# A delta-rule recurrence in 64-token sub-chunks, with the solves made ahead of the state

### Which function is being tuned?

```python
# (1, 1024, 1024) f32; 8 recurrent heads of 64, 8 query heads, 2 kv heads
def rwkv7_time_mix(p, ...):
    p = p + (prev - p) * mu                              # prev: the token before
    r, k, v, wd, ad, gd = jnp.split(p, ...)
    w = -jax.nn.softplus(-(w0 + jnp.tanh(wd) @ w_up)) - 0.5
    decay = jnp.exp(-jnp.exp(w))                         # = exp(-exp(-0.5) * sigmoid(w0 + ..))
    a = jax.nn.sigmoid(a0 + ad @ a_up)
    g = jax.nn.sigmoid(gd) @ g_up
    kk = normalized(k * k_k)
    k = k * (1.0 + (a - 1.0) * k_a)
    def step(S, inp):                                    # S: (H, 64, 64), over all tokens
        sa = jnp.einsum('bhvk,bhk->bhv', S, -kk_t)
        S = S * w_t + sa[..., None] * (kk_t * a_t) + v_t[..., None] * k_t
        return S, jnp.einsum('bhvk,bhk->bhv', S, r_t)
    ...                                                  # group norm, bonus, gate
h = rmsnorm(x); proj = h @ w_in                          # one input projection
mix = concat(rwkv7_time_mix(..), swa_sink_attention(..)) # window of 128, ALiBi, sinks
x = x + mix @ w_out
x = x + (silu(gate) * up) @ w_down                       # gate, up = rmsnorm(x) @ w_gate_up
return rmsnorm(x)
```

### Which lines change?

The state is carried over 16 sub-chunks of 64 tokens. The decays are summed by a scan on VectorE in each sub-chunk, in place of products with a triangle of ones. N (keys against the written keys) is kept whole and made five chunks ahead, two sub-chunks side by side on the 128 partitions. The diagonal inverses of two chunks are made together on 128 lanes. The solve no longer grows the inverse: it couples it once with N (Q), substitutes three times, and gives G and M, which do not depend on the state. The state needs then a recall (alpha by S), a copy, and a carry (G by R) for each sub-chunk. The last chunk has such a solve for its outputs too. Rescaling by the decays moves to GpSimd, and the own tiles and prefetches are placed anew.

```diff
-        def decay_rate(pe, t, b):
-            B.done(pe.matmul(bank[b][:, :], wad[:, t * P:(t + 1) * P], w_upz[:, :], start=True, stop=True), ("sg", t))
-        def a_gate(pe, n, b):
-            B.done(pe.matmul(bank[b][:, :], a_upz[:, p * P:(p + 1) * P], wad[:, c.start * P:c.stop * P], ...), ("a", n))
+        def rates(pe, n, b0, b1):
+            for kind, b, r in (("w", b0, slice(0, HD)), ("a", b1, slice(HD, P))):
+                B.done(pe.matmul(bank[b][:, :], w_a[r, p * P:(p + 1) * P], wad[r, c.start * P:c.stop * P], start=True, stop=True),
+                       (kind, n))
-        def cumulative(pe, t, j, b):
-            for p in (2 * j, 2 * j + 1):
-                mm = pe.matmul(bank[b][:, ...], sg[:, t, p * P:(p + 1) * P], cst[:, C_CUM:C_CUM + P + 1], ...)
+            def summed(n):                                # 8 of them, on VectorE
+                v = cum[:, p, 2 * c.start * (SUB + 1):2 * c.stop * (SUB + 1)]
+                dve.tensor_tensor_scan(v, resets[:, :, :].rearrange("p s n -> p (s n)"), v, 0.0, ALU.mult, ALU.add).then_inc(s_cum, 1)
-        def prepare(dve, t):                              # ab, kkn and kT rescaled on VectorE
+        def rescaled(pool, t):
+            for m in (ab, kT):
+                pool.tensor_tensor(v, v, einv[:, :, :, 1:SUB + 1], ALU.mult).then_inc(s_prep, 1)
+        def decayed(dve, t):
+            dve.scalar_tensor_tensor(v, v, -1.0, ein[:, :, :, 0:SUB], ALU.mult, ALU.mult).then_inc(s_alpha, 1)
+        def against(pe, t, b0, b1, which=slice(0, 2)):    # both products of a chunk
+            for p in range(NP):
+                for e, j in QUADS:
+                    mm = pe.matmul(o[:, which, :], kkn[rows(e), t, p, rows(j)], bk[rows(e), t, p, which, rows(j)], ...)
-        def masked(dve, kind, m, t):
-                B.read(dve.copy_predicated(m[:, e:H:2, :], seen(...), b[:, :]...), (kind, e, t))
+        def keep_inner(act, t):                           # N, unmasked, on ScalarE
+                ins = act.activation(N[t % len(N)][:, e::2, :], b[:, :]...[:, :, 0, :], ACT.Copy)
+        def keep_keys(dve, t):                            # K
+                B.read(dve.tensor_tensor(K[t % len(K)][:, e::2, :], b[:, :]...[:, :, 1, :], mask(C_STR, NP), ALU.mult), outer(e, t))
...
-        LA, LV, LM, LY on 64 partitions, lanes(dve, t, part) for every chunk
+        LA, LV, LM, LY on 128 partitions, lanes(dve, i, part) for every two chunks
...
-            corners(1, t) ... updates(1, t) ... across(t) ... corners(2, t) ... updates(2, t)
-            R low; U low; R high; U high; S, with b and k products of later chunks between
+            def quads(job, lhs, rhs):                     # 16 matmuls of 64x64x64
+            def coupling(u):       quads(("Q", u), XT[u % 2], N[u % len(N)])
+            def substitution(u, k):  quads(("h", k, u), Q, g[(k - 1) % 2] if k else bt)
+            def solved(u):         quads(("G", u), X[u % 2], g[0])
+            def through_keys(u):   quads(("M", u), K[u % len(K)], G)
+            def values_in(t):      # 16: M by vtok, into bank 5 + j, right half
+            def recall(t, j):      # 8: kkn by S, into bank 5 + e, left half
+            def carry(t, j):       # 8: G by R, into bank 5 + j, right half
+            for t in range(LAST):
+                u = t + 1
+                own = u == LAST
+                coupling(u)
+                values_in(t)
+                fill(t, 0)
+                recall(t, 0)
+                substitution(u, 0)                        # own: own_substitution(0) too, and so on
+                fill(t, 1)
+                carry(t, 0)
+                substitution(u, 1)
+                fill(t, 2)
+                recall(t, 1)
+                substitution(u, 2)
+                if t + AHEAD < NT:                        # AHEAD = 5
+                    against(pe, t + AHEAD, 0, 1)
+                elif t == OWN_STEPS:
+                    own_against()
+                fill(t, 3)
+                carry(t, 1)
+                solved(u)
+                if u < LAST:
+                    tokens("bt", u + 1)
+                fill(t, 4)
+                through_keys(u)
+                if u < LAST:
+                    tokens("kt", u + 1)
+                fill(t, 5)
+            out_values(); values_in(LAST)
+            recall(LAST, 0); out_state(0); carry(LAST, 0); out_recalled(0)
+            recall(LAST, 1); out_state(1); out_recalled(1)
...
-        own_of = [[0, 1, 2], [3, 4, 5], [None, 6, 7], [None, 8, 9], [None, None, 10]]
+        own_of = [[0, 1, 2], [3, 4], [5, 6], [7, 8], [9, 10]]      # the first three ahead of the loop
...
+            def recalled(t, j):                           # ScalarE
+                act.wait_ge(s_rr, 2 * t + j)
+                for e in range(2):
+                    ins = act.activation(R[rows(j), e::2, :], bank[5 + e][rows(j), 0:4 * HD]..., ACT.Copy)
+            def coupling(u):                              # VectorE
+                B.read(dve.tensor_tensor(Q[:, :, :], heads(b), mask(C_OFF, H), ALU.mult), ("Q", u))
+            def substitution(u, k):
+                B.read(dve.tensor_tensor(g[k % 2][:, :, :], heads(b), bt[:, :, :], ALU.add), ("h", k, u))
+            def through_keys(u):
+                B.read(dve.tensor_tensor(M[:, :, :], heads(b), kt[:, :, :], ALU.add), ("M", u))
+            def state(t, j):
+                order(dve.tensor_tensor(Sn[:, :, :], v, S[:, :, :], ALU.add))
+                dve.tensor_tensor(S[:, :, :], v, facs[:, :, n].unsqueeze(2).to_broadcast([P, NP, HD]), ALU.mult).then_inc(s_S, 1)
```

More of the change, by code:

```diff
@@ L609, in stage1_scalar @@
                 key_scale(n)
-            exponentials(act, 1, 0, 1)
-            for half in range(2):
-                keep_values(1, half)
+            keep_inner(act, 1)
+            exponentials(act, 2)
+            keep_values(1, 0)
+            keep_values(1, 1)
             def keep_last(p):
@@ L816, in alpha, with rows @@
[L816 to L834 removed]
+        def rows(j):
+            return slice(HD * j, HD * j + HD)
@@ new lines, in hybrid_block, with inner, outer @@
+        QUADS = ((0, 0), (1, 1), (0, 1), (1, 0))
+        def inner(e, t):
+            return ("n" if t == 1 else "nk", e, t)
+        def outer(e, t):
+            return ("k" if t == 1 else "nk", e, t)
+        def against(pe, t, b0, b1, which=slice(0, 2)):
+            kind = "nk" if which == slice(0, 2) else "nk"[which.start]
+            pe.wait_ge(s_prep, 2 * t + 2)
+            pe.wait_ge(s_alpha, t + 1)
+            if t:
+                pe.wait_ge(s_n, 2 * t)
+            for e, b in enumerate((b0, b1)):
+                B.claim(pe, (kind, e, t), b)
+            for p in range(NP):
+                for e, j in QUADS:
+                    o = bank[(b0, b1)[e]][rows(j), p * P:(p + 1) * P].rearrange("p (x n) -> p x n", x=2)
+                    mm = pe.matmul(o[:, which, :], kkn[rows(e), t, p, rows(j)], bk[rows(e), t, p, which, rows(j)],
+                                   start=p == 0, stop=p == NP - 1, skip_group_check=True)
+                    if p == NP - 1 and (e, j) in QUADS[2:]:
@@ new lines, in stage2_tensor, with solve_bank @@
+            halves = (rows(0), rows(1))
+            places = []
+            def solve_bank():
+                places.append(3 + len(places) % 2)
+                return places[-1]
+            def quads(job, lhs, rhs):
+                b = B.claim(pe, job, solve_bank())
+                for h in range(H):
+                    for r in halves:
+                        mm = pe.matmul(b[r, h * HD:(h + 1) * HD], lhs[r, h, :], rhs[r, h, :], start=h == 0, stop=h == H - 1,
+                                       skip_group_check=True)
+                B.done(mm, job)
@@ new lines, in own_through_keys, with own_against @@
+            def own_through_keys():
+                B.emptied(pe, "Hq")
+                quads("Om", K[LAST % len(K)], Hq)
+            def own_against():
+                pe.wait_ge(s_rho, 1)
+                for e in range(2):
+                    B.claim(pe, ("nr", e), e)
+                for p in range(NP):
+                    for e, j in QUADS:
+                        for x in range(2):
+                            o = p * P + x * SUB
+                            mm = pe.matmul(bank[e][rows(j), o:o + SUB], bk[rows(e), LAST, p, x, rows(j)], rown[rows(e), p, rows(j)],
+                                           start=p == 0 and x == 0, stop=p == NP - 1 and x == 1, skip_group_check=True)
+                        if p == NP - 1 and (e, j) in QUADS[2:]:
+                            B.done(mm, ("nr", e))
@@ new lines, in tokens @@
+            def tokens(kind, u):
+                B.claim(pe, (kind, u), 2)
+                for p in range(NP):
+                    mm = pe.transpose(bank[2][:, p * P:(p + 1) * P], bk[:, u, p, kind == "kt", :], ident)
+                B.done(mm, (kind, u))
+            def values_in(t):
+                if t == 0:
+                    for e in range(2):
```

(165 more changed lines are left out.)

959 lines of the change are left out of this document (451 added, 508 removed).

### What did one profiled run look like?

The page is one execution under the profiler, slowest core; times in us unless marked ns, Lnnn a source line. Parts: engine busy times, 40 slices in busy tenths (PEclk is TensorE's granted clock), DMA queues, the critical chain, the costliest instruction groups (busy, mean ns, idle before and its releaser), DMA issues.

```text
span 503.8 us, 9338 instructions; the slowest of 8 cores (489.8 to 503.8 us)
## 1 busy us (share of the span) xinstructions
PE 440.5 (87%) x3890; PEld 359.0 (71%) x3890; DVE 303.1 (60%) x515; ACT 194.7 (39%) x299; POOL 141.6 (28%) x58
## 2 busy tenths in 40 slices
PE   1989999999988695989998897979997899898984
PEld 1768767878867594979887876868763677676773
DVE  2796854138989472847574756785215665665582
ACT  3852235266301222322222221252128466666541
POOL 1591000005533000010000000000008578887891
PEclk9999999999997997999999798989999999999999
DMA  6932011011237227060616137263950799999901
GB/s 199 324 112 82 2 42 42 2 42 43 72 70 210 48 38 189 6 154 8 137 14 160 18 86 214 54 214 89 306 206 1 246 320 326 342 323 321 357 19 42
DMA packets 62297, 68.96 MB, mean 137 GB/s; under 512 B 43440, under 2 KB 52016, under 8 KB 60848
## 3 DMA queue, kind: packets, MB, share of 16 engines
q1 hardware_dynamic: 62256, 68.37, 45.8%
HBM read 61.44 MB, written 6.82 MB: 136 GB/s over the span
## 4 chain that ended last, share of the span: by engine, by line
PE 54%; DMA 20%; DVE 12%; POOL 4%; issue 4%; ACT 3%; SPq 2%; POOLq 0%; DVEq 0%; ACTq 0%
PE bank L1620 14%; PE bank L313 12%; DMA n_scratch<-NB 6%; DMA LA<-n_scratch 4%; DMA f_raw<-in_w_down 3%; PE bank L994 3%; DMA XT<-inv_scratch 3%; POOL rsb L488 3%; PE bank L832 3%; PE bank L977 2%; PE bank L1126 2%; DMA xin<-in_x_t 2%; DMA inv_scratch<-LM 2%; PE bank L1162 1%; PE bank L328 1%
## 5 line engine op out<-in xcount | busy, mean ns | idle before, releaser
L794 POOL TENSOR_TENSOR f_lo<-f_raw,f_hi 128x1024 fp32r<-128x1024 f32 (+2 forms) x17 | 88.1, 5181 | 20.4 <-ACT f_hi L786 20.2
L794 DVE TENSOR_TENSOR f_lo<-f_raw,f_hi 128x3072 fp32r<-128x3072 f32 (+2 forms) x17 | 55.8, 3290 | 29.7 <-ACT f_hi L786 29.6
L313 PE MATMUL bank<-hhi,w_hi 128*128 128x512 f32 x144 | 62.8, 436 | 12.3 <-DVE hlo L629 11.9
L786 ACT ACTIVATE f_hi<-f_raw 128x4096 fp32r<-128x4096 f32 (+1 forms) x17 | 59.6, 3523 | 28.2 <-DMA f_raw<-in_w_gu 16.9
L313 PE MATMUL bank<-hlo,w_hi 128*128 128x512 f32 x144 | 57.0, 396 | 0.0
L313 PE MATMUL bank<-hhi,w_lo 128*128 128x512 f32 x144 | 57.0, 396 | 0.0
L1356 POOL TENSOR_SCALAR sm<-sm 128x8 f32<-128x8 f32 x1 | 0.2, 197 | 160.5 <-DVE sm L1603 160.5
L313 PEld LDWEIGHTS bank<-hhi,w_hi 128*128 128x128 f32 x144 | 27.6, 192 | 20.8 <-DVE hlo L629 14.1
L1620 PE MATMUL bank<-f_hi,h2hi 128*128 128x512 f32 x88 | 35.3, 401 | 6.4 <-issue 4.7
L994 PE MATMUL bank<-XT,Ts 64*64 64x64 f32 x512 | 21.6, 244 | 19.5 <-DMA XT<-inv_scratch 10.3
L498 POOL TENSOR_TENSOR ab<-kkn,ab 128x512 f32<-128x512 f32 x8 | 13.3, 1657 | 81.9 <-DVE kkn L674 81.2
(11 more groups left out here) (242 smaller groups left out, 904.2 us busy)
## 6 DMA issues: line engine op xcount, KB each, us to landing
f_raw<-in_w_gu SPq DMA_DIRECT2D x11, 2048.0 KB, 16.9
f_raw<-in_w_down SPq DMA_DIRECT2D x5, 2048.0 KB, 17.3
w_own<-in_w_in SPq DMA_DIRECT2D x11, 512.0 KB, 6.8
xin<-in_x_t SPq DMA_DIRECT2D x8, 512.0 KB, 12.1
n_scratch<-NB SPq DMA_DIRECT2D x8, 512.0 KB, 4.4
wo<-in_w_out SPq DMA_DIRECT2D x2, 2048.0 KB, 11.1
w_raw<-in_w_in SPq DMA_DIRECT2D x7, 512.0 KB, 4.1
X<-inv_scratch SPq DMA_DIRECT2D x16, 128.0 KB, 3.4
```

What stands on the lines that cost most here:

```text
L313: mm = pe.matmul(o, w[s][:, k, :], x[:, q, k, :], start=k == 0 and n == 0, stop=k == KD - 1 and n == 2)
L786: act.activation(fhi[f % len(fhi)][:, 0:n], fraw[i][:, 0:n], ACT.Copy).then_inc(s_fhi, 1)
L794: eng.tensor_tensor(flo[i][:, c], fraw[i][:, c], fhi[f % len(fhi)][:, c].bitcast(F32), ALU.subtract).then_inc(signal, 1)
```

### What were the times without the change?

| | |
|---|---|
| time, median of 2 runs | 505.18 us (504.01 to 506.36) |
| the profiled execution's own time, its span | 505.55 us, 503.8 us |
| spans of the 8 cores | 489.8 to 503.8 us |
| PE, DVE, ACT, POOL busy | 440.5, 303.1, 194.7, 141.6 us |
| HBM read, written | 61.44 MB, 6.82 MB |
| waits of TensorE between 190 and 400 us, the longest | for XT from HBM: 10.3 us in 4 |

### What was expected?

TensorE's work in order was taken to set most of each recurrence step. The recurrence ending 41 us earlier and the first stage's 7 us gave 48 of 505, or 457, leaned lower to 454 us, range 436 to 474.

### Faster or slower?

New time over old: 0.957, so faster.

The kernel with the change takes 484.24 us (median of 11 runs) against 504.72 us before (10 runs). The ratio is 0.957, with a 95% interval of 0.952 to 0.961: it is faster, by 4.3%, and the time lies above the range that was forecast (436 to 474 us). The profiled execution took 486.73 us, its slowest core's span is 484.9 us. TensorE's mean granted clock is 0.89 to 0.945 on the cores after, where it was 0.961 to 0.972 before.

What follows compares the result with a forecast made beforehand.

Steps and rivals of the forecast that it cites:

- Four steps of 20 us: Recurrence, after the first solve: four steps at 20 us each, from near 195 us to 275.
- a count of 18 us of TensorE's work with two own tiles: Recurrence step after the change: TensorE's work about 14 us, and 18 with two own tiles.
- some 19 us and up to two own tiles at 2.2: Recurrence chunk before the change: TensorE's work, in a chunk that takes 25.2 us.
- A first solve of 23 us: Start of the recurrence: first solve, with three own tiles and three products, from near 172 us to near 195.
- below TensorE: Recurrence step after: VectorE's drains, half an inverse, state and own drains estimated at 12 us, less than TensorE's work.
- About 7 us less: First stage: decay and gate products may overlap and the cumulative products go, saving about 7 us.
- Three steps of 16 to 17 us with attention or the own solve: Late recurrence, after the four steps: three steps at 16 to 17 us each, from 275 us to 325.
- 8 for the last chunk: End of the recurrence: the last chunk runs from 325 us to near 333, instead of ending at 374.6.
- 172 less the 7 us of the first stage: Ahead of the first solve: first inverse lands near 172 us, with the first stage's saving of about 7 us counted separately.

### Why was the prediction wrong?

The forecast was 454 us with a range of 436 to 474, and 484.2 was measured: right in the direction, too large in the gain (51 us against 20.5).

The main cause of the measured gain is that a chunk is less work for TensorE: in the recurrence it is busy for 16.6 us of each chunk in place of 23.4, while it stands idle for 3.3 us of each in place of 3.1. From the state's entry into the first chunk to the end of the recurrence (the first mean over O) it is 151.2 us in place of 195.8, 44.5 less. But the state enters 26.3 us later (205.1 us against 178.8), because a solve of 28.2 us is now made ahead of it. So the recurrence ends 18.2 us earlier, of 18.9 us between the two profiled spans.

The inverses have not left the path. With all of them but the first left out of either kernel, the end of the recurrence comes 30.3 us earlier in the kernel before and still 18.3 in the kernel after. So 12.0 of the 18.2 us are a smaller cost of the inverses (7.7 of 17.8 by the medians of the eight cores). The shorter chunk is worth more: 32.9 us even without the inverses (138.8 against 171.7 us from the state's entry to the end), but the solve ahead of it and a later start then take back 26.7 of them. The whole times say the same within their noise: without the inverses the two kernels are at ratios of 0.949 (0.941 to 0.957) and 0.932 (0.923 to 0.940), 8.5 us apart, where the full kernels are 22 apart.

Point by point:

- Four steps of 20 us, from a count of 18 us of TensorE's work with two own tiles: right in size, but in part by luck. The first four steps took 81.3 us, with 80 forecast, but in turns of about 15.6 and 25.1 us. TensorE's work in them was 68.1 us, 17.0 a step, a little under the count; the other 13.2 us are idle time, for which the forecast had 2 us a step and no reason. With the inverses left out the same four took 65.3 us. For the kernel before the count was sound: some 19 us and up to two own tiles at 2.2, with 23.4 us of work measured, and a step of 23.1 when the inverses were left out.
- A first solve of 23 us, with VectorE "below TensorE" and nothing for a wait on the inverses: this step failed. The solve took 28.2 us, and 22.6 with the inverses left out; the loop of six steps behind it took 119.4 with them and 107.6 without. VectorE was busy for 10.9 us of a step of the loop, near the 12 estimated; what holds the solve is not this sum but its order and its waits. Two things stand in the way. The blocks for the next inverse wait in one DMA queue behind the scatter of the pair before and the loads that wait for it, and VectorE waits for them to land (20.9 us in four waits). Its 8 to 11 us of work on them for each pair stand among the drains that the solve waits for. To move the first part of each inverse behind the drain of M took all but the first of these waits away and gained nothing (487.9 us): 5 us of lane work in one piece then held the next drain, for 2.8 us of wait for TensorE in one place.
- No term for the loads that share the loop. Two megabytes of output weights, loaded in the fourth step, made it 26.3 us long. Loaded behind the loop, they left it at 19.9, the loop at 110.0 and the time at 476.3 us (ratio 0.948 against 0.957, with intervals that meet). This overlaps with the point before, as the load delayed the blocks.
- "About 7 us less" in the first stage: this step failed with its sign. The products of decay and gate did overlap: two products of a pair took 1.06 us, where one alone had taken 0.86. But the third and fourth square sums, now side by side, put a wait of 2.2 us in front of TensorE, and it ran at half rate for the 20 us behind it. With these sums in turn the wait goes, the first solve starts 11.2 us earlier, and the kernel takes 475.3 us (ratio 0.943 against 0.957, 7 us). With the wait kept and filled with idle work the clock stays full and the first solve starts 7.4 us earlier; its whole time (479.8 us) is not apart from the unfilled one. So some 11 us of the 30 by which the end of the recurrence came later than forecast were lost here.
- Three steps of 16 to 17 us with attention or the own solve, and 8 for the last chunk: terms too small. From the start of the sixth solve to the end of the recurrence it took 70.0 us (286.4 to 356.4), with 58 forecast. TensorE's own work in this stretch is 59.5 us, more than the forecast gave to work and waits together. Leaving the inverses out does not shorten it (73.5 us), so they are not its cause. The longest single wait is 4.4 us, for a copy of R that stands behind eight exponentials on ScalarE. How the other idle time comes about no run tells apart.

The sum of the misses: the first solve starts 10.7 us late (175.7 against 172 less the 7 us of the first stage), it takes 6.4 us more up to the loop, the first four steps 1.3, the rest 12: 30.4 us at the end of the recurrence. So the failed terms are the first stage, the wait for the inverses in the first solve, and the attention, own solve and last chunk.

On the clock: the Trainium skill, page "TensorE: Matmul & The Clock Gate", section "Part 1: The HAM clock gate", has TensorE run at one of two rates, 2.4 GHz when it has been busy and 1.2 GHz after idling. In the first stage the trace agrees: on the slowest core the granted clock is 1.00 ahead of the wait and 0.50 behind it, and three matmuls take 0.80 or 1.49 us. The same page, section "HAM oscillation", describes waits between bursts of matmuls that bring the half rate back each time. The 4.0 us of wait in the second step, with the group behind it at 1.97 us instead of 1.08 to 1.15, is of this kind; a wait of 2.35 us in the fourth step was followed by a group at 1.15.

What stays open: whether the gains of the two edits (the square sums in turn, the output weights later) add up, as no kernel had both, what the filled wait is worth in whole time, and why the kernel with the inverse moved behind M is slower as a whole.

### What carries over to other kernels?

When work is moved off the critical path, ask in which queue and in whose program order it now stands: an inverse made ahead is still late if its gather waits behind its predecessor's scatter, and its work on the lanes still delays the drains around it. A count of TensorE's work gives the step well where little waits (23.1 us measured, 23 counted), so put its terms beside a list of every new wait, with its length, the half rate that may follow, and the large loads that share the time. Then compare busy and idle time, and each step by itself: here four steps came to the sum that was forecast, though every second one held a wait that nobody had counted. To leave one suspected part out of both kernels, old and new, tells how much of a gain is its hiding and how much is the rest, and how much it still costs.

### What did the runs show of the hardware?

A short wait can cost several times its length. After 2.2 us without a matmul, behind a stretch with many products of two columns, three matmuls of 512 columns took 1.49 us instead of 0.80 for 20 us. It isn't certain each time: in the kernel after, one core with the same wait of 2.23 us kept its clock at 1.00, and its first solve starts 9 us ahead of the next core's. In the kernel with the later output weights four of the eight cores show a clock of 0.50 from 100 to 110 us, two 0.67 and 0.69, and two 1.00; with the wait filled or taken away all eight show 1.00.

A scan over 128x520 elements took 1.16 us (four in 4.63), where an addition of 128x512 took 0.69 (VectorE, both).

VectorE is stretched by GpSimd. The same product of 128x8 elements took 2.21 us once and 0.17 the other three times; the long one began at 156.49 us, 1.2 us after a GpSimd addition began, and ended with it. VectorE's lines, then GpSimd's, of the kernel after:

```profile
156.49 2.21 DVE L970 TENSOR_TENSOR LM<-LA 128x8 f32<-128x8 f32 x1 [6.49 <-DMA LA<-n_scratch]
...
195.10 0.17 DVE L970 TENSOR_TENSOR LM<-LA 128x8 f32<-128x8 f32 x1 [4.31 <-DMA LA<-n_scratch]
```

```profile
155.25 3.42 POOL L1457 TENSOR_TENSOR x_last<-hhi,hlo 128x1536 f32<-128x1536 f32 x1 [1.68 <-PE bank L321]
```

The Trainium skill, page "SBUF — State Buffer", section "Who interferes with whom", says that a VectorE instruction with two inputs in SBUF contends with a GpSimd instruction that reads SBUF, and that the port pair they share is an exclusive lock. The trace agrees: 156.49 + 2.21 is 158.70 us, and 155.25 + 3.42 is 158.67. On the other six cores where the VectorE product began second it took 1.51 to 3.38 us and ended with the GpSimd addition too. On core 4 it began first, at 145.91 us against 146.03, and took 0.17 us.
